# A hybrid decoder trunk on eight cores: gram beats spread, the second inversion moved into the delta rule, keys asked for ahead of an item's own weights

## The chip, the cores and the metric

The kernel runs on the 8 cores of one Trainium2 chip. The time is the device time of the slowest core in microseconds (us). Every core holds the whole sequence's keys and values and computes 256 of the 2048 output rows; no core waits for another. TensorE is called PE below, VectorE DVE, ScalarE ACT, GpSimd POOL and SyncE SP; SP issues nearly all DMAs.

## The reference

One block of a decoder, `x + RMSNorm(Mixer(RMSNorm(x)))`, float32, 2048 rows of 1024 channels. One input projection feeds three branches, whose outputs are gated, projected, merged by sigmoid gates and projected once more:

```python
def reference(x, ...):
    h = rms_norm(x, norm_pre[l])
    proj = jnp.einsum('bld,dn->bln', h, w_in[l])
    y_a = gdn_branch(...)        # gated delta rule, 4 heads of 128, chunked
    y_b = diff_attn_branch(...)  # two softmax maps per head, 4 heads, ALiBi
    y_c = short_conv_branch(...)
    branch_out = jnp.einsum('blkw,kwd->blkd', branches, w_branch[l])
    merged = jnp.sum(gates * branch_out, axis=2)
    out = jnp.einsum('bld,de->ble', merged, w_out[l])
    x = x + rms_norm(out, norm_post[l])
```

The delta rule solves, per chunk of keys, a unit lower triangular system whose matrix comes from the keys' gram products, `lower = strict(k_beta k^T * decay)`, and carries a state from chunk to chunk.

## The kernel before

It goes through four stages, each written out by hand per engine, with semaphores between the engines.

**Units.** `FULL` lists 16 projections of the whole sequence (4 heads each of delta keys k, delta values v, attention keys K, attention values V). A unit is four blocks of 512 rows; a block is 24 matmuls of 512 columns (three per 128 channels, since every operand is split into a high and a low part). Weights come by `load_wide` on SP, ACT makes the high part (`wide_high`), POOL the low one (`wide_low`).

**Beats.** The 32 blocks of the K and V units are called beats (`BEATS`, beats 0 to 15 K, 16 to 31 V). With the delta keys done, work of the delta rule is hung on the beats: from beat `GRAM_FROM` = 2 on, one chunk c of 128 rows per beat. SP loads its keys and decays (`load_gram`, two transfers of 256 KB), PE transposes the keys and takes their gram (L1134 and L1047 after the block's matmuls), ACT and DVE make the coefficients, DVE multiplies (`chunk_low`), and SP stores transposed keys and the lower matrix (two transfers of 256 KB more). The diagonal 32x32 blocks of eight chunks at a time are inverted on DVE: SP loads them (`load_blocks`, four transfers of 128 KB), DVE does 31 row steps (`inverse_rows`, each up to two products and two subtractions, shared out to the beats by `inverse_groups`), ACT turns the result (`invert_turn`), SP stores both (`store_inverse`). The first inversion has beats 15 to 20, the second 23 to 29; both use the same tiles, so the second load waits for the first inversion, and DVE's start of the second for the first one's store. In the last beat DVE copies the low part of the core's own rows (`xo_lo`, L2061), after the second inverse is stored. SP works through the beats in a written order, so whatever it waits for holds up all that stands behind.

**Delta rule.** `OWNS` lists 56 projections of the core's own rows ("own blocks"), with weights by `load_own` (four slots, each asked when the block three before is done), `own_high` on ACT and `own_low` on POOL (for blocks 2 and 4 on DVE). Blocks 0 to 4 are done first, then 16 chunks with two or so blocks in each (`CHUNK_OWNS`). A chunk on PE: pair product, values turned, keys times state, a product Y1, an own block, Tr (L1047 on resid and Tt), a turn, Z2, the other own block, the state's product, Y2. On DVE: v_beta, resid, Tt64, an own block's evacuation, the new state, Tt, the other evacuation. On POOL: k_dec, state_d, the next chunk's pair matrix, two `own_low`. SP loads a chunk two ahead (`load_chunk`).

**Attention and merge.** Eight items (4 heads, two tiles of own rows each), `j` = -1 to 8, interleaved with the remaining own blocks. In iteration j SP stores and loads own weights (`att_owns(j)`), loads the next head's values, and, where t is 1, waits for the scores of item j and loads queries and keys of head h+2 (`load_queries`, `load_keys`: 2 MB of keys, two slots). Then the branches are projected, gated, merged and projected.

The order of SP in attention, before:

```python
for n, o in enumerate(att_owns(j)):
    store_own(o - 1)
    load_own(o + 4)
    ...
if t == 1 and 0 <= h < H - 2:
    sp.wait_ge(A["score"], scores_before(j + 1))
    load_queries(h + 2, h + 3, A["q_rest_ld"])
    load_keys(h + 2)
```

## Time and profile before

| what | value |
|---|---|
| time, median of 3 runs | 863.4 us (862.45 to 865.64) |
| the profiled execution's own time | 861.5 us |
| its span, on the slowest core (core 4) | 859.7 us (other cores from 846.0) |
| PE busy | 813.1 us (95%) |
| DVE, ACT, POOL busy | 480.7, 344.8, 366.1 us |
| DMA queue of SP and ACT's first | 123.31 MB, 52.3% of 16 engines' span |

The span is one core's time from its first to its last instruction; the rest of the execution's time lies around it. A line number names the line of the kernel that issued an instruction; many instructions of DVE, ACT and POOL go through helpers (L1842, L1845, L1434, L921) and are told apart by the tiles that they write and read. In a row of the timeline the columns are the start in us, the time in us, the engine, the line, the operation, out<-in, partitions x elements; "x4" is a merged run of four; in brackets is the time that the engine stood idle before, and what it waited for.

### The profile page before, as it was taken

How to read it: one execution, taken by the hardware profiler on the slowest of the kernel's cores; microseconds unless marked ns; L12 is line 12 of the kernel's file. 1: busy time of each engine (PE TensorE's matmuls, PEld its weight loads, DVE VectorE, ACT ScalarE, POOL GpSimd, SP SyncE). 2: the span in 40 equal slices, each digit the busy share in tenths (PEclk: the TensorE clock that was granted, in tenths of full speed). 3: DMA queues.
4: the chain of work that ended last, by engine and by line, in shares of the span. 5: the costliest groups of instructions: out<-in, count | busy, mean ns of one | idle time of the engine just before them, and what ended most of it. 6: DMA issues, size and time to landing. Idle time of an engine off the chain costs nothing.

```text
span 859.7 us, 13466 instructions; the slowest of 8 cores (846.0 to 859.7 us)
## 1 busy us (share of the span) xinstructions
PE 813.1 (95%) x5077; PEld 708.7 (82%) x5077; DVE 480.7 (56%) x910; ACT 344.8 (40%) x671; POOL 366.1 (43%) x221
## 2 busy tenths in 40 slices
PE   5999999999998799879989999999999989999997
PEld 3677888888887687768889999999999877889995
DVE  5882958655421226737783334554453656574894
ACT  6762213111454455310113243443334545556762
POOL 3781111111332424111156676677655665454720
PEclk9989999999999889999999999999999999999899
DMA  7521232214787998662287668875885858835881
GB/s 197 173 99 49 80 117 70 77 68 97 152 218 182 228 230 204 167 164 89 101 234 192 185 203 216 249 211 158 212 226 182 240 150 224 214 118 173 257 300 50
DMA packets 114256, 145.17 MB, mean 169 GB/s; under 512 B 32336, under 2 KB 80656, under 8 KB 110864
## 3 DMA queue, kind: packets, MB, share of 16 engines
q1 hardware_dynamic: 106048, 123.31, 52.3%
q10 hardware_dynamic: 8144, 21.01, 7.9%
q8 instruction: 41, 0.67, 0.4%
q14 instruction: 23, 0.19, 0.1%
HBM read 107.55 MB, written 36.73 MB: 168 GB/s over the span
## 4 chain that ended last, share of the span: by engine, by line
PE 36%; DMA 5%; DVE 5%; issue 2%; ACT 1%; POOL 1%; SPq 1%; DVEq 0%; ACTq 0%; POOLq 0%
PE bank L1047 9%; PE bank L1041 7%; PE bank L1042 6%; PE bank L1043 6%; DMA k_in<-k_parts 4%; DVE s_buf L1845 2%; PE bank L1293 1%; PE bank L1268 1%; PE bank L1244 1%; PE bank L1316 1%; DVE gated L1842 1%; DMA wb_raw<-w_branch 1%; PE bank L1199 1%; DVE s_buf L2216 1%; PE bank L1331 1%
## 5 line engine op out<-in xcount | busy, mean ns | idle before, releaser
L921 POOL TENSOR_TENSOR w_r<-w_slot,w_r 128x1024 fp32r<-128x1024 f32 x68 | 172.1, 2531 | 232.3 <-ACT w_r L1434 225.9
L1041 PE MATMUL bank<-xT_hi,w_r 128*128 128x512 f32 x512 | 207.5, 405 | 16.1 <-DVE xT_lo L1845 9.4
L1042 PE MATMUL bank<-xT_lo,w_r 128*128 128x512 f32 x512 | 202.6, 396 | 0.0
L1043 PE MATMUL bank<-xT_hi,w_r 128*128 128x512 f32 x512 | 202.6, 396 | 0.0
L1041 PE MATMUL bank<-xo_hi,w_r 128*128 128x256 f32 (+1 forms) x448 | 132.6, 296 | 2.4 <-DVE xo_lo L2061 1.9
L1434 ACT ACTIVATE w_r<-w_slot 128x1024 fp32r<-128x1024 f32 (+1 forms) x74 | 74.6, 1029 | 144.8 <-DMA w_slot<-w_full 89.4
L1041 PEld LDWEIGHTS bank<-xT_hi,w_r 128*128 128x128 f32 x512 | 98.6, 192 | 39.9 <-DVE xT_lo L1845 11.2
L1042 PE MATMUL bank<-xo_lo,w_r 128*128 128x256 f32 (+1 forms) x448 | 127.5, 285 | 0.0
L1043 PE MATMUL bank<-xo_hi,w_r 128*128 128x256 f32 (+1 forms) x448 | 127.3, 284 | 0.0
L1043 PEld LDWEIGHTS bank<-xT_hi,w_r 128*128 128x128 f32 x512 | 98.3, 192 | 21.1
L1042 PEld LDWEIGHTS bank<-xT_lo,w_r 128*128 128x128 f32 x512 | 98.5, 192 | 20.4 <-issue 1.0
L1041 PEld LDWEIGHTS bank<-xo_hi,w_r 128*128 128x128 f32 x448 | 85.8, 191 | 4.9 <-DVE xo_lo L2061 2.3
L1042 PEld LDWEIGHTS bank<-xo_lo,w_r 128*128 128x128 f32 x448 | 85.7, 191 | 0.8 <-issue 0.5
L1043 PEld LDWEIGHTS bank<-xo_hi,w_r 128*128 128x128 f32 x448 | 85.7, 191 | 0.0
L1845 DVE SCALAR_TENSOR_TENSOR stage<-raw,vec,stage 128x2048 f32<-128x2048 f32 x24 | 66.6, 2776 | 0.9
L921 POOL TENSOR_TENSOR raw<-raw,stage 128x512 fp32r<-128x512 f32 x16 | 17.5, 1094 | 81.8 <-ACT stage L1434 81.8
L1842 DVE TENSOR_TENSOR state<-state_d,bank 128x512 f32<-128x512 f32 x14 | 9.6, 688 | 64.3 <-PE bank L1047 64.3
L1842 DVE TENSOR_TENSOR raw<-bank,rs_pre 128x512 f32<-128x512 f32 x36 | 23.9, 685 | 38.4 <-PE bank L1043 34.9
L921 POOL TENSOR_TENSOR pairM<-low,consts 128x512 f32<-128x512 f32 x16 | 21.1, 1316 | 55.8 <-DMA ktok<-ktok_all 55.8
L1845 DVE SCALAR_TENSOR_TENSOR xT_lo<-stage,vec,xT_hi 128x512 fp32r<-128x512 f32 x32 | 40.5, 1320 | 5.1 <-ACT xT_hi L1434 5.1
L1434 ACT ACTIVATE v_new<-bank 128x512 f32<-128x512 f32 x15 | 9.0, 597 | 78.1 <-PE bank L1047 78.1
L2216 DVE CUSTOM_DVE_ANT_0 s_buf<-bank,alibi 128x512 f32<-128x512 f32 x48 | 30.8, 684 | 16.2 <-PE bank L1293 16.1
(229 smaller groups left out, 1460.4 us busy)
## 6 DMA issues: line engine op xcount, KB each, us to landing
w_slot<-w_own SPq DMA_DIRECT2D x56, 512.0 KB, 5.2
kv_saved<-stage ACTq DMA_DIRECT2D x8, 1024.0 KB, 4.2
k_in<-k_parts SPq DMA_DIRECT2D x8, 1024.0 KB, 11.4
w_slot<-w_full SPq DMA_DIRECT2D x14, 512.0 KB, 4.5
stage<-x_pieces SPq DMA_DIRECT2D x6, 1024.0 KB, 5.8
wb_raw<-w_branch SPq DMA_DIRECT2D x24, 256.0 KB, 4.5
kT<-kv_saved SPq DMA_DIRECT2D x16, 256.0 KB, 6.8
dec<-cum_rows SPq DMA_DIRECT2D x16, 256.0 KB, 6.6
```

The lines of the kernel that those rows point to most:

```text
L921: return pool.tensor_tensor(out_, a, b, op)
L1041: pe.matmul(dst, lhs[0], rhs[0], start=first, stop=False)
L1042: pe.matmul(dst, lhs[0], rhs[1], start=False, stop=False)
L1043: return pe.matmul(dst, lhs[1], rhs[0], start=False, stop=last)
L1047: last = pe.matmul(dst[:, h * P:(h + 1) * P], lhs[:, h, :], rhs[:, h, :], start=True, stop=True)
L1199: last = pe.transpose(bank[1][:, h * P:(h + 1) * P], vT[p][:, h, :], ident)
L1244: last = pe.matmul(bank[1][0:HALF, h * HALF:(h + 1) * HALF], low[p][HALF:P, h, 0:HALF], Tt64[p][HALF:P, h, HALF:P], start=True, stop=True)
L1268: last = pe.matmul(bank[2][0:HALF, h * HALF:(h + 1) * HALF], T11[:, h, :], Z2[:, h, :], start=True, stop=True)
L1434: return act.activation(out_, in_, func, **kw)
L1842: return dve.tensor_tensor(out_, a, b, op)
L1845: return dve.scalar_tensor_tensor(out_, a, s, b, op0, op1)
L2216: dve.tensor_tensor_reduce(s_buf[p][:, m, g * R:g * R + w], bank[n % SCORE_BANKS][:, 0:w], alibi[t][:, g * R:g * R + w], 1.0, -3e38, ALU.a ...
```

## The change

Five things move; no matrix product, vector operation or transfer is added or dropped, apart from a second set of the inversion's three tiles in the room of the alibi table.

- `GRAM_AT`: chunks 0 to 7 keep beats 2 to 9; chunk 8 + i has beat 10 + 2i, so the last is at beat 24, not 17.
- The first inversion starts at beat 15 as before and has twelve beats (15 to 26); its turn and store are at beat 27. Its blocks are loaded at the same beats as before.
- The second inversion leaves the beats. SP loads its blocks after the last beat, ahead of the delta rule's first chunk; DVE starts it ahead of chunk 0 and does two groups of rows in each of chunks 0 to 5; ACT turns it and SP stores it in chunk 6, ahead of chunk 8's loads. The alibi table's three loads are in chunks 7 to 9, not 6 to 8.
- SP asks for own weights 0 and 1 at beat 28, not 20. The own rows' copy on DVE waits for the first inverse's store and for the lower matrices' stores.
- In attention, queries and keys of head h+2 are asked for at the head of iteration j, ahead of its own weights.

```diff
-GRAM_FROM = 2
-INV_FROM, INV_BEATS = (15, 23), (6, 7)
-BLOCK_CHUNKS = (BATCH + 2, BATCH + 3, BATCH + 3, BATCH + 4)
+GRAM_AT = [2 + c for c in range(8)] + [10 + 2 * c for c in range(8)]
+INV_FROM, INV_BEATS = 15, 12
+INV_CHUNKS = 6
+BLOCK_BEATS = [GRAM_AT[7] + n for n in (3, 4, 4, 5)]
-ALIBI_CHUNKS = (6, 7, 8)
+ALIBI_CHUNKS = (7, 8, 9)
+def chunk_at(n):
+    return GRAM_AT.index(n) if n in GRAM_AT else -1
...
+        inv_prod = [inv_prod, room("inv_prod1", [P, SUB * SUB])]
+        inv_L = [inv_L, room("inv_L1", [P, SUB, SUB])]
+        inv_Tt = [inv_Tt, room("inv_Tt1", [P, SUB, SUB])]
...
             def load_blocks(b, subs=range(SUBS)):
-                need(sp, C["inv_done"], b)
...
             for n, (u, rb) in enumerate(BEATS):
                 if rb == 0 and u + 1 < len(FULL):
                     load_wide(WIDE.index(u + 1))
-                c = n - GRAM_FROM
-                if 0 < c + 1 < TILES:
-                    load_gram(c + 1)
-                if c in BLOCK_CHUNKS:
-                    load_blocks(0, [s for s in range(SUBS) if BLOCK_CHUNKS[s] == c])
-                if 0 <= c - 1 < TILES:
-                    store_ktok(c - 1)
-                if 0 <= c - 2 < TILES:
-                    store_low(c - 2)
-                if c == TILES + 2:
+                if chunk_at(n + 1) > 0:
+                    load_gram(chunk_at(n + 1))
+                if n in BLOCK_BEATS:
+                    load_blocks(0, [s for s in range(SUBS) if BLOCK_BEATS[s] == n])
+                if chunk_at(n - 1) >= 0:
+                    store_ktok(chunk_at(n - 1))
+                if chunk_at(n - 2) >= 0:
+                    store_low(chunk_at(n - 2))
+                if n == INV_FROM + INV_BEATS:
+                    store_inverse(0)
+                if n == GRAM_AT[-1] + 4:
                     load_own(0)
                     load_own(1)
-                if n == INV_FROM[0] + INV_BEATS[0]:
-                    store_inverse(0)
-                if c - 2 == TILES - 1:
-                    load_blocks(1)
-                if n == INV_FROM[1] + INV_BEATS[1]:
-                    store_inverse(1)
             load_own(2)
             load_own(3)
             full_over(sp)
+            load_blocks(1)
...
+                if c == INV_CHUNKS:
+                    store_inverse(1)
                 if c + 2 < TILES:
                     load_chunk(c + 2)
...
                 h, t = j // OWN_TILES, j % OWN_TILES
+                if t == 1 and 0 <= h < H - 2:
+                    sp.wait_ge(A["score"], scores_before(j + 1))
+                    load_queries(h + 2, h + 3, A["q_rest_ld"])
+                    load_keys(h + 2)
                 for n, o in enumerate(att_owns(j)):
                     store_own(o - 1)
                     load_own(o + 4)
...
-                if t == 1 and 0 <= h < H - 2:
-                    sp.wait_ge(A["score"], scores_before(j + 1))
-                    load_queries(h + 2, h + 3, A["q_rest_ld"])
-                    load_keys(h + 2)
...
+                if c == INV_CHUNKS:
+                    invert_turn(1)
...
             def inverse_start(b):
-                if b:
-                    dve.wait_ge(C["inv_st"], 32 * b)
-                else:
+                if b == 0:
...
                 if n == len(BEATS) - 1:
-                    dve.wait_ge(C["inv_st"], 64)
+                    dve.wait_ge(C["inv_st"], 32)
+                    for p in range(2):
+                        dve.wait_ge(low_st[p], 16 * TILES // 2)
                     dve.wait_ge(xo_done, 2 * OWN_TILES)
...
+            inverse_start(1)
+            groups = inverse_groups(2 * INV_CHUNKS)
             for c in range(TILES + 1):
...
                 if c < TILES and CHUNK_OWNS[c]:
                     take_own(CHUNK_OWNS[c][0])
+                if c < INV_CHUNKS:
+                    inverse_rows(1, groups[2 * c])
                 if 0 <= old < TILES - 1:
                     new_state(old)
...
                     for o in CHUNK_OWNS[c][1:]:
                         take_own(o)
+                if c < INV_CHUNKS:
+                    inverse_rows(1, groups[2 * c + 1])
```

The other engines' loops over the beats take `c = chunk_at(n)` (and `chunk_at(n - 1)`, `chunk_at(n - 2)`) where they had `n - GRAM_FROM`, and the inversion's tiles carry the index of the batch.

## Rows read from the trace of the kernel before

**Rows 1.** Cores: span and mean granted TensorE clock.

```profile
core 4: 859.7 us, clock 0.977
...
core 7: 855.0 us, clock 0.988
```

**Rows 2.** Waits of PE, core 4: us in total, times, longest us.

```profile
PE bank L1134 <- DMA kT<-kv_saved: 10.2, 3, 6.5
...
PE bank L1293 <- DMA k_in<-k_parts: 1.4, 2, 1.0
```

**Rows 3.** Waits of PE, core 7.

```profile
PE bank L1134 <- DMA kT<-kv_saved: 10.0, 3, 4.2
```

**Rows 4.** Tile kT: turning of the keys on PE; ns min/median/max, first and last start.

```profile
L1134 PE MATMUL bank<-consts,kT x64: 270/272/477, 228.6 to 346.8; 128*128 128x128 f32 x64
```

**Rows 5.** Timeline of PE, core 4, beats to chunk 2.

```profile
284.25 1.12 PE L1134 MATMUL bank<-consts,kT 128*128 128x128 f32 x4 [6.51 <-DMA kT<-kv_saved]
...
346.43 0.66 PE L1134 MATMUL bank<-consts,kT 128*128 128x128 f32 x4 [2.53 <-DMA kT<-kv_saved]
...
385.94 0.80 PE L1041 MATMUL bank<-xT_hi,w_r 128*128 128x512 f32 x1 [5.29 <-POOL w_r L921]
...
433.44 0.39 PE L1041 MATMUL bank<-xo_hi,w_r 128*128 128x264 f32 x1 [1.88 <-DVE xo_lo L2061]
...
447.58 0.36 PE L1041 MATMUL bank<-xo_hi,w_r 128*128 128x256 f32 x1 [0.30 <-DVE q_raw L1842]
...
479.41 1.05 PE L1047 MATMUL bank<-resid,Tt 128*128 128x128 f32 x8
```

**Rows 6.** Windows, core 4: us, busy us of PE, PEld, DVE, ACT, POOL, granted clock, DMA share, GB/s.

```profile
290.00:330.00 40.00, 40.00 (x205) 34.18 (x204) 9.44 (x22) 20.77 (x82) 17.44 (x13) 0.93 0.90 229
380.00:390.00 10.00, 4.71 (x13) 3.45 (x12) 0.69 (x1) 2.91 (x2) 2.35 (x1) 0.66 0.96 336
430.00:450.00 20.00, 17.62 (x123) 16.64 (x122) 17.04 (x19) 4.24 (x4) 10.64 (x7) 0.91 0.80 227
```

**Rows 7.** Timeline of SP, core 4.

```profile
371.99 3.32 SPq L726 DMA_DIRECT2D inv_L<-low_all  x4
375.35 1.63 SPq L620 DMA_DIRECT2D w_slot<-w_full  x1
...
689.01 0.33 SPq L672 DMA_DIRECT2D w_slot<-w_own  x1
```

**Rows 8.** Chain that ended last, core 4: start, us, what.

```profile
704.54 15.84 DMA k_in<-k_parts
```

**Rows 9.** Timeline of DVE, core 4, second inversion and chunk 2.

```profile
398.82 2.83 DVE L1842 TENSOR_TENSOR inv_prod<-inv_Tt,inv_L 128x110 f32<-128x110 f32 x2
...
402.54 0.64 DVE L1842 TENSOR_TENSOR inv_prod<-inv_Tt,inv_L 128x126 f32<-128x126 f32 x2
...
406.45 0.68 DVE L1842 TENSOR_TENSOR stage<-bank,rs_pre 128x512 f32<-128x512 f32 x1
...
474.95 0.69 DVE L1842 TENSOR_TENSOR v_beta<-bank,coef 128x512 f32<-128x512 f32 x1 [0.78 <-PE bank L1199]
475.84 1.13 DVE L1845 SCALAR_TENSOR_TENSOR resid<-bank,ab_exp,v_beta 128x128 f32<-128x128 f32 x4 [0.20 <-PE bank L1047]
...
485.37 0.69 DVE L1842 TENSOR_TENSOR state<-state_d,bank 128x512 f32<-128x512 f32 x1 [5.33 <-PE bank L1047]
```

**Rows 10.** Timeline of POOL, core 4, the same stretches and the last beat's end.

```profile
397.99 3.16 POOL L921 TENSOR_TENSOR w_r<-w_slot,w_r 128x1024 fp32r<-128x1024 f32 x1 [12.11 <-ACT w_r L1434]
...
433.50 1.89 POOL L969 MEMSET Ts<- 128x1024 f32 x2 [1.30 <-DVE xo_lo L2061]
...
471.99 4.86 POOL L921 TENSOR_TENSOR w_r<-w_slot,w_r 128x1024 fp32r<-128x1024 f32 x2
...
477.80 1.05 POOL L921 TENSOR_TENSOR state_d<-state,tab_e_last 128x512 f32<-128x512 f32 x1
```

**Rows 11.** Tile inv_L: SP's issues of its loads, ns min/median/max.

```profile
L726 SPq DMA_DIRECT2D inv_L<-low_all x8: 325/610/1722, 306.4 to 374.7; - x8
```

More of the change, by code:

```diff
@@ L952, in _ @@
             for n, (u, rb) in enumerate(BEATS):
-                c = n - GRAM_FROM
-                if 0 <= c < TILES:
+                c = chunk_at(n)
+                if c >= 0:
                     pool.wait_ge(cumB_ld[c % 2], 16 * (c // 2 + 1))
@@ L1126, in _ @@
                 full_block(u, rb)
-                c = n - GRAM_FROM
-                if 0 <= c < TILES:
+                c = chunk_at(n)
+                if c >= 0:
                     pe.wait_ge(kT_ld[c % 2], 16 * (c // 2 + 1))
@@ L1600, in _ @@
                     f(tab["lnss"][:, H * c:H * (c + 1)], cols, ACT.Ln, bias=eps).then_inc(C["ln"], 1)
-                c -= 1
-                if 0 <= c < TILES:
+                c = chunk_at(n - 1)
+                if c >= 0:
                     act.wait_ge(C["logc"], c + 1)
@@ L1611, in _ @@
                     wide_high(WIDE.index(u + 1))
[L1612 removed]
+                if n == INV_FROM + INV_BEATS:
                     invert_turn(0)
[L1614 to L1615 removed]
                 if u == len(FULL) - 1 and rb == 2:
@@ L2001, in inverse_start @@
             def inverse_start(b):
-                if b:
-                    dve.wait_ge(C["inv_st"], 32 * b)
-                else:
+                if b == 0:
                     dve.wait_ge(stored[1], so_far[1])
                     dve.wait_ge(conv_done, CONVS.index(LAST_SECOND) + 1)
-                inverse_step(0, dve.memset(inv_Tt[:, :, :], 0.0))
+                inverse_step(0, dve.memset(inv_Tt[b][:, :, :], 0.0))
                 dve.wait_ge(C["inv_step"], inv_ops[0])
-                inverse_step(0, dve.memset(inv_Tt[:, :, :].rearrange("p c i -> p (c i)")[:, 0::SUB + 1], 1.0))
-                inv_last[1] = inv_ops[0]
+                inverse_step(0, dve.memset(inv_Tt[b][:, :, :].rearrange("p c i -> p (c i)")[:, 0::SUB + 1], 1.0))
+                inv_last[0] = inv_last[1] = inv_ops[0]
             def inverse_rows(b, rows):
@@ L2024, in inverse_rows @@
                         at = half * SUB * SUB // 2
-                        prods[half] = inv_prod[:, at:at + n * rest].rearrange("p (c i) -> p c i", i=rest)
+                        prods[half] = inv_prod[b][:, at:at + n * rest].rearrange("p (c i) -> p c i", i=rest)
                         dve.wait_ge(C["inv_step"], inv_last[half])
-                        inverse_step(half, tt(prods[half], inv_Tt[:, half:j + 1:2, j:j + 1].to_broadcast([P, n, rest]),
-                                              inv_L[:, j + 1:SUB, j:j + 1].rearrange("p i o -> p o i").to_broadcast(
+                        inverse_step(half, tt(prods[half], inv_Tt[b][:, half:j + 1:2, j:j + 1].to_broadcast([P, n, rest]),
+                                              inv_L[b][:, j + 1:SUB, j:j + 1].rearrange("p i o -> p o i").to_broadcast(
                                                   [P, n, rest]), ALU.mult))
@@ L2031, in inverse_rows @@
                         dve.wait_ge(C["inv_step"], inv_last[half])
-                        below = inv_Tt[:, half:j + 1:2, j + 1:SUB]
+                        below = inv_Tt[b][:, half:j + 1:2, j + 1:SUB]
                         inverse_step(half, tt(below, below, prods[half], ALU.subtract))
@@ L2041, in chunk_low @@
                 tt(dec[c % DECS][:, :, :], hp(bank[6 + c % 2]), dec[c % DECS][:, :, :], ALU.mult).then_inc(C["low"], 1)
-            groups = [inverse_groups(n) for n in INV_BEATS]
+            groups = inverse_groups(INV_BEATS)
             for n, (u, rb) in enumerate(BEATS):
-                c = n - GRAM_FROM - 1
-                if 0 <= c < TILES:
+                c = chunk_at(n - 1)
+                if c >= 0:
                     at = slice(H * c, H * (c + 1))
@@ L2063, in _ @@
                 take_block(u, rb)
-                for b in range(len(INV_FROM)):
-                    i = n - INV_FROM[b]
-                    if i == 0:
-                        inverse_start(b)
-                    if 0 <= i < INV_BEATS[b]:
-                        inverse_rows(b, groups[b][i])
+                if n == INV_FROM:
+                    inverse_start(0)
+                if INV_FROM <= n < INV_FROM + INV_BEATS:
+                    inverse_rows(0, groups[n - INV_FROM])
             full_over(dve)
```

25 lines of the change are left out of this document (12 added, 13 removed).

## The prediction

> **What bounds the kernel now.** I read the cores first: the slowest, core 4, has a span of 859.7 us, core 7 one of 855.0 [rows 1]. The profiled execution took 861.5, core 4's span and 1.8 us around it; the median of the runs shown is 863.4, so a sum made against this execution is scaled by 863.4/861.5 = 1.0022. TensorE (PE) is the busiest engine, so I next looked for the places where PE stands, first by what it waited for, then by when.
>
> In the beats (K and V units, with a gram after each of sixteen beats) PE of core 4 waited three times for a gram's keys, 10.2 us in all, and core 7 three times for 10.0 [rows 2, 3]. The sixteen grams take their first and last keys at 228.6 and 346.8 [rows 4]. From 290 to 330 the granted clock is 0.93, which costs 40 x 0.07 = 2.8 us [rows 6]; without that and the waits a beat is (118.2 - 10.2 - 2.8)/15 = 7.0, an estimate. The longest wait, 6.5, stands before 284.25 [rows 5], and (284.25 - 6.5 - 228.6)/7.0 = 7.0, so it is gram 7's. The other two, 3.7 together, come later, the last of them, 2.5, at gram 15. From 290 to 330 the DMA engines are busy 0.90 and move 229 GB/s [rows 6]: the keys are late because the DMA is full at one gram per beat.
>
> At 385.94 PE waits 5.3 us for the split of a unit's weights [rows 5]. The cause is on SP: it waits for the first inversion to end before it may load the second batch of blocks, issues these at 371.99, and only then, at 375.35, asks for that unit's weights [rows 7]. In the 10 us around the wait the granted clock is 0.66, a mean of the levels 2.4 and 1.2 GHz [rows 6]: 10 x 0.34 = 3.4 us more.
>
> At 433.44 PE waits 1.9 for the copy of the own rows, which DVE holds back until the second inverse is stored [rows 5]. From 430 to 450 the clock is 0.91: 20 x 0.09 = 1.8 [rows 6].
>
> In attention PE waits twice for keys, 1.4 us [rows 2]. The chain of waits shows the first of these transfers as 15.84 us from 704.54 on, asked behind an item's own weights [rows 8].
>
> **The change part by part**, for core 4.
>
> *Spread grams.* Grams 0 to 8 keep their beats, 9 to 15 get two beats each; no instruction is added. The 6.5 us at gram 7 stay. The 3.7 after it go, because the four 256 KB transfers that belong to a gram come half as often. Bounds: 0 and -3.7; I take -3.7.
>
> *First inversion over twelve beats, second batch not loaded in between.* SP's wait ahead of the unit's weights goes: -5.3, and the clock's -3.4. Late next is the store of the first inverse at beat 27, which SP waits for before it asks for own weights 0 and 1 (moved from beat 20 to 28); the last unit's weights, asked at beat 24, are ahead of it. I cost this at nothing: ScalarE splits these own weights at beat 30 only, and DVE's load per beat falls. Four of its wider row steps take from 402.54 to 406.45, 0.98 each [rows 9], so two or three of them a beat are 2 to 2.9 us. If that cover is gone, PE waits for own block 0 as long as the inversion runs past beat 27.
>
> *Second inversion out of the beats.* The copy of the own rows no longer waits for it, so the 1.9 go. But the four block loads now stand on SP between the last beat and the first chunk's loads, behind which the weights of own block 4 are asked. The same four took SP 3.32 us in the beats, and one of them 0.61 at the median [rows 7, 11]. Today own block 4 starts at 447.58 [rows 5], 14.1 after PE took up own block 0 and 16.0 after the last beat. With 2.4 to 3.3 of issues ahead, 2.8 in the middle, it starts 14.1 + 2.8 = 16.9 after the last beat: +0.9. The lowered clock, which today runs while that chain is under way and so costs nothing twice, follows the longer wait: +1.8. DVE also zeroes the second tile ahead of chunk 0: one memset, of which GpSimd does two like it in 1.89 [rows 10]: +0.9. Together +3.6. Bounds: -3.7 (the chain to block 4 has slack that I don't see, and both 1.9 and 1.8 are saved) and +6.
>
> *Its rows between the chunks' work.* Twelve groups of two to four rows, 1.6 to 3 us each, two per chunk in chunks 0 to 5. The first of a chunk lies where DVE idles 5.33 us before the state update [rows 9]: nothing. The second runs ahead of v_beta, from 474.95 - 0.78 = 474.17 on. DVE's residual ends at 476.97 and PE takes it at 479.41 [rows 5, 9], so there are 0.78 + 2.44 = 3.2 us of slack, 1.0 beyond a group of 2.2. But GpSimd is then in two splits of own weights, 471.99 to 476.85 [rows 10], and DVE's products read two SBUF tiles, as the splits do. Where they met in the beats, a pair of products took 2.83 instead of 0.64, till just past the split's end at 401.15, and that split 3.16 instead of 2.43 [rows 9, 10]. So a group waits for the split then running, 0.3 to 2.7 us, 1.5 in the middle: 0.5 beyond the slack, six times, +3. Bounds: 0, and 6 x 1.7 = +10 for the longest of these waits. GpSimd's own delay is covered by its idle time before the next chunk's pair product.
>
> The Trainium skill ("SBUF — State Buffer", Who interferes with whom) says that a DVE instruction with two SBUF inputs and a GpSimd instruction that reads SBUF exclude each other, and that the second to issue blocks until the first is done. The trace agrees (2.83 against 0.64).
>
> *Store and turn of the second inverse at chunk 6, alibi a chunk later.* Two SP issues, a ScalarE copy and a wait stand ahead of chunk 8's loads, which are asked two chunks before their use; alibi is read first in attention. Nothing; without that cover, one late landing at chunk 8, some 3 us, as the four issues of [rows 7].
>
> *Keys and queries ahead of the own weights.* They wait for scores that PE has done before SP asks for own weights at 689.01 [rows 7], so the four issues move ahead of that request and hold nothing up; 15.84 us of transfer then end near 705, not 720. Gone: 1.4. The own weights and values asked at 689 queue behind 2 MB of keys, but both are used an item later. Bounds: -3 and +1 (own weights late).
>
> Sum: -3.7 - 8.7 + 3.6 + 3 - 1.4 = -7.2; 861.5 - 7.2 = 854.3, scaled **856.2**. Core 7 has 10.0 us of late keys [rows 3], so it falls below 855.0 as well and does not hold the time up.
>
> **The rivals.** *All hidden* (0.14): own block 4 in time, groups inside the slack. For it: the idle 5.33 and 0.78 of DVE [rows 9]. Then -12.4 - 3.7 - 1.4 = -17.5: 844.0, scaled 845.9.
>
> *The spreading does not do what it says* (0.16): the backlog of grams 0 to 8 makes later keys late all the same. For it: the longest wait comes at gram 7, in the part that is not spread. Against it: half the gram traffic per beat from then on. Sum -3.5: 858.0, scaled 859.9.
>
> *Slower, by the shared port* (0.15): in each of chunks 0 to 5 the second group is kept out not by one GpSimd instruction but by the whole string behind it, both splits, k_dec and state_d, to 478.85 [rows 10]. That is a wait of 4.7, 3.7 beyond the slack, six times 22 in place of 3: 873.3, scaled 875.2. It decides against the change from a wait of 2.7 us per group on (1.7 x 6 = 10.2, what the rest saves). Against it: in the beats the one wait shown ended with one split [rows 9, 10].
>
> **How the numbers follow.** My forecast has 0.55, with 851 to 861 as its own range. A measurement of this kernel can tell about 0.5%, 4.3 us, from no change. Faster by more (under 859.1): 0.47 of the forecast's 0.55, all of the hidden case, 0.05 of the unspread one: 0.66. Within it: 0.08 + 0.11 + 0.03 = 0.22. Slower: 0.12, all from the port. The range of 846 to 867 leaves out most of the port's case and the edge of the hidden one, about 0.18 in all.
>
> **What would show it.** Right: from gram 9 on no idle PE before a gram; none near 385; a wait before own block 4 with a fall of the clock behind it; products of over 2 us in chunks 0 to 5 beside GpSimd's splits; keys for the third head issued near 687. Wrong: late keys at grams 9 to 15; PE idle before its Tr products in chunks 0 to 5 of over 1.7 us each; the first inversion running past beat 27, with own block 0 late.

## The result, and the profile after

The changed kernel takes 870.8 us (866.49 to 892.92, nine runs), the kernel before 865.64 beside it; the ratio is 1.0071, 95% interval 1.005 to 1.0092. It is slower by 0.7%, where 856.2 was forecast. The profiled execution took 870.96. Its cores:

```profile
core 0: 857.7 us, clock 0.988
core 1: 869.2 us, clock 0.977
...
core 4: 855.2 us, clock 0.984
```

Core 4, the slowest before [rows 1], is 4.5 us shorter; core 1 is now the slowest. What PE waited for on core 1 from 405 to 560 (in total, times, longest):

```profile
PE bank L1050 <- DVE q_raw L1851: 10.5, 1, 10.5
PE bank L1056 <- issue: 5.9, 5, 1.7
PE bank L1056 <- DVE resid L1854: 3.6, 1, 3.6
```

The first stands before own block 4, the other two before Tr products. ("issue" names no releaser; the DVE rows below end just ahead of each.) When, on PE's timeline:

```profile
411.63 0.39 PE L1052 MATMUL bank<-xT_hi,w_r 128*128 128x512 f32 x1
411.86 0.28 PE L1050 MATMUL bank<-xo_hi,w_r 128*128 128x264 f32 x1
...
434.14 0.55 PE L1050 MATMUL bank<-xo_hi,w_r 128*128 128x256 f32 x1 [10.52 <-DVE q_raw L1851]
...
459.52 1.65 PE L1056 MATMUL bank<-resid,Tt 128*128 128x128 f32 x8 [3.57 <-DVE resid L1854]
...
489.62 0.91 PE L1056 MATMUL bank<-resid,Tt 128*128 128x128 f32 x6 [1.36 <-issue]
```

The beats went as the change meant them to: the last one ends at 412.0, own block 0 follows at once where core 4 waited 1.9 for xo_lo [rows 5], and no wait near 385 and none for a gram's keys from gram 9 on is left. Then PE stands 10.5 us. Two windows, one that holds this wait and one just behind the next of 3.57, have granted clocks of 0.80 and 0.77, means of the levels 2.4 and 1.2 GHz (columns: busy us of PE, weight loads, DVE, ACT, POOL, then clock, DMA share, GB/s):

```profile
412.00:435.00 23.00, 12.48 (x101) 12.30 (x100) 11.66 (x16) 4.24 (x4) 7.25 (x6) 0.80 0.79 215
...
460.00:475.00 15.00, 15.00 (x110) 14.30 (x109) 8.41 (x28) 3.81 (x6) 6.86 (x4) 0.77 0.32 89
```

The cause of the first is on SP:

```profile
412.05 0.33 SPq L684 DMA_DIRECT2D w_slot<-w_own  x1
412.55 5.89 SPq L737 DMA_DIRECT2D inv_L<-low_all  x4
418.53 2.88 SPq L782 DMA_DIRECT2D vT<-kv_saved  x1
...
423.32 2.73 SPq L800 DMA_DIRECT2D Ts<-diag  x4
426.09 2.12 SPq L684 DMA_DIRECT2D w_slot<-w_own  x4
```

Own weights 4 are asked 14 us after own weights 3. The four block loads alone take 5.89, where [rows 7, 11] gave 3.32 and four times 0.61, and the first issue behind them, 2.88, is held up too. So the split of own weights 4 on DVE comes late, and the evacuation q_raw, for which PE waits, stands on DVE behind it:

```profile
432.43 1.23 DVE L1851 TENSOR_TENSOR w_r<-w_slot,w_r 128x1024 fp32r<-128x1024 f32 x1 [10.50 <-ACT w_r L1443]
```

The second wait is on DVE and POOL. DVE in chunk 0, then in chunk 2 (x2 is a merged pair):

```profile
447.60 2.58 DVE L1851 TENSOR_TENSOR inv_prod<-inv_Tt,inv_L 128x58 f32<-128x58 f32 x2
450.10 3.38 DVE L1851 TENSOR_TENSOR inv_Tt<-inv_Tt,inv_prod 128x58 f32<-128x58 f32 x2
...
458.26 1.12 DVE L1854 SCALAR_TENSOR_TENSOR resid<-bank,ab_exp,v_beta 128x128 f32<-128x128 f32 x4
...
482.79 2.81 DVE L1851 TENSOR_TENSOR inv_prod<-inv_Tt,inv_L 128x136 f32<-128x136 f32 x2
485.52 1.33 DVE L1851 TENSOR_TENSOR inv_Tt<-inv_Tt,inv_prod 128x136 f32<-128x136 f32 x2
486.78 0.70 DVE L1851 TENSOR_TENSOR inv_prod<-inv_Tt,inv_L 128x128 f32<-128x128 f32 x2
487.40 0.48 DVE L1851 TENSOR_TENSOR inv_Tt<-inv_Tt,inv_prod 128x128 f32<-128x128 f32 x2
...
488.40 1.12 DVE L1854 SCALAR_TENSOR_TENSOR resid<-bank,ab_exp,v_beta 128x128 f32<-128x128 f32 x4
```

and POOL:

```profile
447.56 4.88 POOL L930 TENSOR_TENSOR w_r<-w_slot,w_r 128x1024 fp32r<-128x1024 f32 x2 [0.78 <-ACT w_r L1443]
...
479.33 4.87 POOL L930 TENSOR_TENSOR w_r<-w_slot,w_r 128x1024 fp32r<-128x1024 f32 x2
484.17 1.20 POOL L930 TENSOR_TENSOR k_dec<-ktok,tab_k_decay 128x512 f32<-128x512 f32 x1
485.33 1.18 POOL L930 TENSOR_TENSOR state_d<-state,tab_e_last 128x512 f32<-128x512 f32 x1
```

In chunk 2 a pair of products and a pair of subtractions take 2.81 and 1.33; the next pairs, of nearly the same size, take 0.70 and 0.48. The difference, 2.1 + 0.85 = 3.0 us, ends when POOL's string of splits, k_dec and state_d ends, at 486.5. Taken one by one, the first three instructions of these pairs are

```profile
482.79 1.67 DVE L1851 TENSOR_TENSOR inv_prod<-inv_Tt,inv_L 128x136 f32<-128x136 f32 x1
484.38 1.22 DVE L1851 TENSOR_TENSOR inv_prod<-inv_Tt,inv_L 128x119 f32<-128x119 f32 x1
485.52 1.14 DVE L1851 TENSOR_TENSOR inv_Tt<-inv_Tt,inv_prod 128x136 f32<-128x136 f32 x1
```

They end at 484.46, 485.60 and 486.66, each some 0.2 behind one of POOL's: the second split (484.20), k_dec (485.37), state_d (486.51). So DVE is not shut out in one piece; here it gets one instruction in for each of GpSimd's. Resid then ends at 489.52 and PE's wait at 489.62. In chunk 0 the whole first group meets the pair product, two splits, k_dec and state_d and takes from 445.55 to 454.97.

**A table by stage** carries the comparisons below. Each core's PE rows give the ends of the stages: the last block of the beats (counted from the span's start), the start of own block 4, of the first, sixth and eighth chunk's Tr products, of the first attention scores, and the span's end. Each number is the time since the one left of it, median of the eight cores of the profiled execution. The ratio is that of the times of all runs to the kernel before on the same chip, with its interval. For e2, e3, e4 and e9 some cores show a lower granted clock than the others in attention (their last stage is left out) and in many of the timed runs, so their ratios lean high and the stages are the better measure.

| kernel | beats end | own block 4 | 1st Tr | 6th Tr | 8th Tr | scores | end | ratio |
|---|---|---|---|---|---|---|---|---|
| before | 421.1 | 16.4 | 19.9 | 62.8 | 25.2 | 111.9 | 195.3 | 1 |
| changed | 408.4 | 20.5 | 25.0 | 72.4 | 26.0 | 112.4 | 193.5 | 1.0071 (1.005 to 1.0092) |
| e1_own4_first | 410.2 | 12.0 | 30.2 | 72.4 | 25.6 | 112.4 | 193.3 | 1.0065 (1.0035 to 1.0096) |
| e2_no_rows | 409.0 | 21.0 | 21.5 | 63.7 | 26.0 | 112.9 | – | 1.0016 (0.9976 to 1.0055) |
| e3_first_slot | 408.5 | 20.8 | 21.5 | 69.8 | 31.6 | 113.3 | – | 1.0185 (1.0138 to 1.0231) |
| e4_unspread | 415.2 | 20.2 | 24.7 | 72.5 | 25.5 | 112.2 | – | 1.023 (1.0158 to 1.0301) |
| e5_mid_spread | 413.9 | 18.1 | 20.7 | 62.8 | 25.5 | 111.9 | 194.6 | 0.9911 (0.9879 to 0.9944) |
| e6_no_blocks | 408.6 | 15.6 | 21.1 | 62.8 | 27.3 | 111.9 | 193.7 | 0.9893 (0.985 to 0.9936) |
| e7_keys_behind | 408.5 | 21.4 | 25.2 | 72.5 | 25.8 | 113.0 | 195.6 | 1.0112 (1.0058 to 1.0166) |
| e8_blocks_later | 419.2 | 16.6 | 20.8 | 62.8 | 25.3 | 113.1 | 195.4 | 0.9995 (0.9955 to 1.0035) |
| e9_small_splits | 408.3 | 21.0 | 21.7 | 64.9 | 26.4 | 113.1 | – | 1.0024 (0.9968 to 1.008) |
| e10_mid_earlier | 414.2 | 15.9 | 21.2 | 62.8 | 25.2 | 112.2 | 192.5 | 0.9867 (0.9821 to 0.9912) |
| e11_whole_rows | 408.8 | 18.2 | 21.5 | 62.8 | 26.8 | 112.4 | 193.0 | 0.9883 (0.9819 to 0.9946) |
| e12_blocks_behind | 412.4 | 14.7 | 21.7 | 72.9 | 34.1 | 113.0 | 194.5 | – |

The change by its stages: -12.7 in the beats, +4.1, +5.1, +9.6, +0.8 and +0.5 from there to attention, -1.8 in it; in sum +5.6. The ratio makes it 865.64 x 0.0071 = +6.1. Up to the first scores the stages sum to 657.3 before and 664.7 in the changed kernel; the same sum is used below.

### The profile page after: what moved, and what is told of

Same layout as the page of the kernel before. It is cut to its first block, busy times and chain, and to the rows that moved or that the text cites. A ratio compares the mean times of both kernels' runs of the same rounds, so it can differ in the third digit from the quotient of the medians.

```text
span 869.2 us, 13478 instructions; the slowest of 8 cores (852.1 to 869.2 us)
## 1 busy us (share of the span) xinstructions
PE 813.0 (94%) x5077; PEld 709.6 (82%) x5077; DVE 506.1 (58%) x910; ACT 346.3 (40%) x671; POOL 367.3 (42%) x221
## 4 chain that ended last, share of the span: by engine, by line
PE 74%; DMA 8%; DVE 8%; issue 4%; ACT 3%; SPq 3%; POOL 0%; DVEq 0%; ACTq 0%; POOLq 0%
PE bank L1050 18%; PE bank L1052 18%; PE bank L1051 18%; PE bank L1056 9%; DMA low_all<-dec 3%; DVE s_buf L1854 2%; PE bank L1090 2%; DMA w_slot<-w_own 2%; DMA kT<-kv_saved 1%; DMA stage<-x_pieces 1%; PE bank L1325 1%; DVE gated L1851 1%; PE bank L1302 1%; PE bank L1253 1%; DMA diag<-inv_prod 1%
## 5 line engine op out<-in xcount | busy, mean ns | idle before, releaser
L1050 PE MATMUL bank<-xT_hi,w_r 128*128 128x512 f32 x512 | 205.1, 401 | 12.4 <-DVE xT_lo L1854 10.0
L1052 PE MATMUL bank<-xT_hi,w_r 128*128 128x512 f32 x512 | 200.6, 392 | 0.0
L1050 PE MATMUL bank<-xo_hi,w_r 128*128 128x256 f32 (+1 forms) x448 | 134.5, 300 | 10.5 <-DVE q_raw L1851 10.5
L1051 PE MATMUL bank<-xo_lo,w_r 128*128 128x256 f32 (+1 forms) x448 | 129.3, 289 | 0.0
L1052 PE MATMUL bank<-xo_hi,w_r 128*128 128x256 f32 (+1 forms) x448 | 129.1, 288 | 0.0
L1050 PEld LDWEIGHTS bank<-xT_hi,w_r 128*128 128x128 f32 x512 | 97.1, 190 | 35.4 <-DVE xT_lo L1854 11.9
L1052 PEld LDWEIGHTS bank<-xT_hi,w_r 128*128 128x128 f32 x512 | 96.9, 189 | 20.8
L1050 PEld LDWEIGHTS bank<-xo_hi,w_r 128*128 128x128 f32 x448 | 87.9, 196 | 12.6 <-DVE w_r L1851 10.7
L1051 PEld LDWEIGHTS bank<-xo_lo,w_r 128*128 128x128 f32 x448 | 87.7, 196 | 0.9 <-issue 0.5
L1052 PEld LDWEIGHTS bank<-xo_hi,w_r 128*128 128x128 f32 x448 | 87.6, 195 | 0.0
L930 POOL TENSOR_TENSOR pairM<-low,consts 128x512 f32<-128x512 f32 x16 | 24.7, 1546 | 68.7 <-DMA ktok<-ktok_all 68.7
L1851 DVE TENSOR_TENSOR inv_prod<-inv_Tt,inv_L 128x110 f32<-128x110 f32 (+35 forms) x122 | 50.1, 450 | 0.2
L930 POOL TENSOR_TENSOR raw<-raw,stage 128x512 fp32r<-128x512 f32 x16 | 17.5, 1092 | 73.2 <-ACT stage L1443 73.2
L1854 DVE SCALAR_TENSOR_TENSOR xT_lo<-stage,vec,xT_hi 128x512 fp32r<-128x512 f32 x32 | 44.2, 1437 | 1.4 <-ACT xT_hi L1443 1.4
```

The costliest lines, as they stand in the source:

```text
L930: return pool.tensor_tensor(out_, a, b, op)
L1050: pe.matmul(dst, lhs[0], rhs[0], start=first, stop=False)
L1051: pe.matmul(dst, lhs[0], rhs[1], start=False, stop=False)
L1052: return pe.matmul(dst, lhs[1], rhs[0], start=False, stop=last)
L1851: return dve.tensor_tensor(out_, a, b, op)
L1854: return dve.scalar_tensor_tensor(out_, a, s, b, op0, op1)
```

## The experiments

**What the rows and the loads cost.** First the second inversion's row steps were left out, then its loads as well:

```diff
-                    inverse_rows(1, groups[2 * c])
+                    inverse_rows(1, [g for g in groups[2 * c] if g == SUB - 2])
...
-                    inverse_rows(1, groups[2 * c + 1])
+                    inverse_rows(1, [g for g in groups[2 * c + 1] if g == SUB - 2])
```

> The changed kernel (870.8) without 30 of the second inversion's 31 row steps, so that the diagonal blocks of chunks 8 to 15 are not inverted; its loads, its zeroing, the last row step, turn and store stay. Theory (half to two thirds of what is given back is DVE's row steps meeting GpSimd in chunks 0 to 5): no wait of 3.5 us ahead of the first Tr products and none of 1 to 1.8 in the chunks after, nor the clock's fall there; from the first to the sixth Tr products 63 us as before, not 72; 856 to 860. The wait ahead of own block 4 stays at 7 to 11. Rival (the handover alone gives the time back, the row steps only fill waits that are there for another reason): 868 to 871.

The first Tr products come 3.5 us sooner after own block 4, the sixth 8.7 sooner after the first: the rows cost 12.2. The wait before own block 4 stays (21.0). The ratio of 1.0016 makes 861.1 into 862.5, above the 856 to 860 expected, but the stages are those of the theory: up to the scores they sum to 654.1, 10.6 below the changed kernel. The rival's 868 falls.

```diff
             full_over(sp)
-            load_blocks(1)
...
-                    inverse_rows(1, groups[2 * c])
...
-                    inverse_rows(1, groups[2 * c + 1])
...
```

> The changed kernel without the second inversion's four block loads and all its row steps (chunks 8 to 15 get no inverted diagonal blocks); zeroing, turn and store stay. Set against the run without row steps, which kept the loads, it prices the loads alone. Theory (own block 4 is late because its weights stand behind these slow issues): own block 4 starts 14 to 16 us after the last beat, not 19 to 22, PE's wait ahead of it falls to 2 to 4, the cores are 4 to 6 us shorter than without the rows alone. Rival (the faster beats end into a DMA that is full, and the first chunk's loads and weights are late by themselves): own block 4 still 18 to 21 after the last beat, cores within 2 us.

Own block 4 starts 15.6 after the last beat, not 21.0: the loads cost 5.4, as the theory had it. Without loads and rows the change would have been worth 1.1%, 854.2 us in these runs. The same bytes in long pieces were put back into that kernel:

```diff
+            for s in range(SUBS):
+                sp.dma_start(inv_L[1][s * SUB:(s + 1) * SUB, :, :].rearrange("p i j -> p (i j)"),
+                             low_all[BATCH + s, 0:2].rearrange("h (a i) j -> (h a) (i j)", a=SUB // 2)).then_inc(C["inv_ld"], 16)
```

> The kernel without block loads and row steps (854.2), with four loads of the same 512 KB put back in the same place of SP's order, but of 4 KB pieces, not of 128 bytes (other numbers of the same array; chunks 8 to 15 get no inverted diagonal blocks). Theory (the loads cost 7 to 8 us because thousands of 128-byte pieces hold SP's issues and the DMA engines up): own block 4 again 14 to 17 us after the last beat, within 2 us of the kernel without loads. Rival (it is the place in SP's order, or the bytes, whatever the pieces): own block 4 18 to 22 after the last beat, 5 to 8 us above the kernel without loads.

Own block 4 starts after 18.2: half way, and in the rival's range. On SP (core 1):

```profile
412.48 0.33 SPq L684 DMA_DIRECT2D w_slot<-w_own  x1
412.98 1.89 SPq L776 DMA_DIRECT2D inv_L<-low_all  x4
414.97 0.74 SPq L786 DMA_DIRECT2D vT<-kv_saved  x1
...
423.01 3.01 SPq L684 DMA_DIRECT2D w_slot<-w_own  x4
```

The four issues take 1.89, not 5.89, but own weights 4 are still asked 10.5 after own weights 3. Of 5.4 us some 2.8 belong to the short pieces and 2.6 to the bytes and the place; neither theory holds alone, and the ratios of the two runs do not differ beyond their intervals, so that in time the split of the 5.4 is not shown.

**Is it the port?** GpSimd's splits in chunks 0 to 5 cut to one eighth, the row steps whole; ScalarE copies the other seven eighths (its lines are left out here):

```diff
+                    k = 1 if FIRST_OWNS + 2 <= o < FIRST_OWNS + 2 + 2 * INV_CHUNKS else KT
-                    tt(as_r(own_raw[o % 4])[:, :, :], own_raw[o % 4][:, :, :],
+                    tt(as_r(own_raw[o % 4])[:, 0:k, :], own_raw[o % 4][:, 0:k, :],
...
```

> The changed kernel with its second inversion whole, but GpSimd's splits of own weights 7 to 18 (those of chunks 0 to 5) cut to one eighth, some 0.3 us each instead of 2.4; ScalarE copies the other seven eighths in place, so the low parts of these weights are not the true ones. Theory (the row steps cost time because they and these splits keep each other out; DVE's own load is no problem): the waits ahead of the Tr products in chunks 1 to 6 go or fall under 0.5, the first to sixth Tr products take 63 to 65 us, not 72, and the cores are 9 to 13 us shorter than the changed kernel's. Rival (DVE is simply late, its rows being in front of v_beta and resid whatever GpSimd does): waits of 1 to 1.8 stay in each chunk, at most 4 us gained.

From the first to the sixth Tr products it is 64.9 us, to 0.1 on every core, at a clock of 1.00; up to the scores the stages sum to 655.4, 9.3 below the changed kernel, as the theory had it. PE's waits from 405 to 560 on core 1:

```profile
PE bank L1051 <- DVE q_raw L1857: 10.7, 1, 10.7
PE bank L1057 <- ACT Z L1444: 1.5, 2, 1.2
PE bank L1057 <- DVE resid L1860: 0.5, 1, 0.5
```

and the window between those products, in the changed kernel and here (busy PE, weight loads, DVE, ACT, POOL, clock, DMA share, GB/s):

```profile
459.50:532.40 72.90, 66.99 (x561) 63.55 (x561) 56.92 (x149) 22.04 (x33) 44.16 (x24) 0.95 0.58 157
```

```profile
454.50:519.60 65.10, 63.38 (x561) 60.65 (x561) 47.83 (x149) 31.39 (x43) 27.39 (x25) 1.00 0.66 177
```

The same 149 DVE instructions are busy 9.1 us less: the time that an instruction is kept out counts as busy. So (25.0 - 21.7) + (72.4 - 64.9) = 10.8 of the rows' 12.2 us are DVE and GpSimd keeping each other out, and DVE being late by itself is at most the rest. This is shown for the splits; that it is a shared port no run shows. That is what the Trainium skill ("SBUF — State Buffer", Who interferes with whom) says. By that rule one side is kept out for a whole instruction of the other, and the trace agrees (the first product of chunk 2 ends 0.26 behind the split).

**Rows where DVE seemed idle.** One group in each of chunks 1 to 6, in the first place only:

```diff
-            groups = inverse_groups(2 * INV_CHUNKS)
+            groups = inverse_groups(INV_CHUNKS)
...
-                if c < INV_CHUNKS:
-                    inverse_rows(1, groups[2 * c])
+                if 1 <= c <= INV_CHUNKS:
+                    inverse_rows(1, groups[c - 1])
...
-                if c < INV_CHUNKS:
-                    inverse_rows(1, groups[2 * c + 1])
```

> The changed kernel (870.8) with the second inversion's rows in six groups, not twelve, each in the first of the two places (ahead of the new state) of chunks 1 to 6; nothing in chunk 0 and nothing ahead of v_beta. Theory (the second place is what costs, since DVE is there in GpSimd's string of two splits, k_dec and state_d, with PE's Tr products waiting for it; the first has 5 us of idle DVE): the waits ahead of the Tr products go, up to 1 us of the state update each may come, 858 to 863. Rival (the row steps meet GpSimd wherever they are, the first place too, as pair products of over 2 us there would show): 866 to 871.

The rival holds: up to the scores the stages sum to 665.5, where the changed kernel has 664.7. (The ratio, 1.0185, is that of two runs alone.) The first Tr products lose their wait (21.5), but the stages up to chunk 8 cost 69.8 + 31.6 - 88.0 = 13.4. A bad chunk and a good one on DVE (core 1):

```profile
469.11 3.91 DVE L1851 TENSOR_TENSOR inv_prod<-inv_Tt,inv_L 128x110 f32<-128x110 f32 x2
472.95 2.60 DVE L1851 TENSOR_TENSOR inv_Tt<-inv_Tt,inv_prod 128x110 f32<-128x110 f32 x2
...
478.14 0.68 DVE L1851 TENSOR_TENSOR state<-state_d,bank 128x512 f32<-128x512 f32 x1
...
511.64 0.60 DVE L1851 TENSOR_TENSOR inv_prod<-inv_Tt,inv_L 128x110 f32<-128x110 f32 x2
512.16 0.44 DVE L1851 TENSOR_TENSOR inv_Tt<-inv_Tt,inv_prod 128x110 f32<-128x110 f32 x2
```

and POOL in the good one:

```profile
511.77 4.49 POOL L930 TENSOR_TENSOR pairM<-low,consts 128x512 f32<-128x512 f32 x1 [1.57 <-DMA ktok<-ktok_all]
```

The same shape takes 3.91 and 2.60 beside the pair product and the splits, 0.60 and 0.44 where DVE was there first; then it is GpSimd's pair product that takes 4.49, otherwise 1.27. It ends at 516.26, 1.1 behind the last of DVE's row steps (515.13), so here it got in only when DVE's string was over. The idle time of DVE is GpSimd's time: a place is free only if both engines are.

**The place on SP.** Own weights 4 ahead of the block loads:

```diff
             full_over(sp)
+            load_own(4)
             load_blocks(1)
...
             load_chunk(0)
-            load_own(4)
```

> The changed kernel (870.8), with SP asking for own weights 4 ahead of the second batch's four block loads, not behind them and the first chunk's loads; nothing else moves. Theory (the time is given back in two places: own block 4's weights stand on SP behind twelve slow issues, and DVE's inversion rows meet GpSimd in the first chunks): own weights 4 are asked for about 10 us earlier, PE's wait ahead of own block 4 falls from 7 to 11 us to under 3 and most of the clock's fall with it, so 863 to 866. Rival (the transfers themselves are late, the DMA being full at the end of the beats, or the next late thing is the first chunk's loads and takes the wait's place): 869 to 872.

Own block 4 comes 8.5 us sooner, as the theory had it, but the first Tr products after it 5.2 later. PE on core 1:

```profile
424.57 0.36 PE L1050 MATMUL bank<-xo_hi,w_r 128*128 128x256 f32 x1 [0.87 <-DVE q_raw L1851]
...
433.97 0.77 PE L1056 MATMUL bank<-Ts,pairM 128*128 128x128 f32 x2 [6.31 <-POOL pairM L930]
```

The wait turned up at chunk 0's loads, which still stand behind the blocks, as in the rival: 3.3 us net by the stages, and by its ratio no difference from the changed kernel that its interval can tell. So everything was put ahead of the blocks, with the rows a chunk later:

```diff
             full_over(sp)
-            load_blocks(1)
...
             load_chunk(1)
+            load_blocks(1)
...
-                if c < INV_CHUNKS:
-                    inverse_rows(1, groups[2 * c])
+                if 1 <= c <= INV_CHUNKS:
+                    inverse_rows(1, groups[2 * c - 2])
...
+                    inverse_rows(1, groups[2 * c - 1])
```

> The changed kernel (870.8) with the second batch's block loads issued behind the first two chunks' loads and own weights 4 to 7, and with the row steps a chunk later, in both places of chunks 1 to 6. Nothing is left out. Theory (the loads cost what they do by their place ahead of the first chunk; the row steps cost about the same wherever both places are used): own block 4 15 to 17 us after the last beat instead of 19 to 23, no wait of 3.5 us ahead of the first Tr products, so the first Tr products 37 to 39 after the last beat instead of 43 to 48; from there to chunk 8 the rows cost 10 to 13 as before; 862 to 866, still not faster than the kernel before. Rival (the bytes and pieces hold the queue wherever they are, and the wait turns up at the weights of own blocks 8 and on): own block 4 in time, but first to sixth Tr products 75 us or more, 868 to 872.

The first Tr products start 36.4 us after the last beat, as before (36.3), not 45.5: the handover's loss is one of place, as the theory said (own block 4 itself comes after 14.7; the rest is that chunk 0 has no rows now). But from there to chunk 8 it costs 72.9 + 34.1 - 88.0 = 19.0 instead of 10 to 13. The excess is in the stage that holds chunk 6 (34.1). On core 1, ACT and then PE:

```profile
533.00 1.96 ACT L1443 ACTIVATE inv_prod<-inv_Tt 128x1024 f32<-128x1024 f32 x1 [7.87 <-DVEq L2043]
534.87 0.58 ACT L1443 ACTIVATE Z<-bank 128x512 f32<-128x512 f32 x1
...
535.50 2.08 PE L1056 MATMUL bank<-Z,Ts 128*128 128x128 f32 x8 [3.82 <-ACT Z L1443]
```

The rows were moved a chunk later, but the turn was left in chunk 6: ACT waits there for DVE's last rows, and Z, which PE needs, stands behind the turn. In the changed kernel ACT takes up the turn without a wait, at 536.66. So this run does not price the rows alone. The time, 867.9 and 876.9 beside a median of 862.2, is above the theory's 862 to 866 and too few for an interval; the rival's 75 us up to the sixth Tr products did not come either (72.9).

**The beats.** Grams back to one per beat in the changed kernel, and, in the kernel before, the block loads alone moved on SP:

```diff
-GRAM_AT = [2 + c for c in range(8)] + [10 + 2 * c for c in range(8)]
+GRAM_AT = [2 + c for c in range(16)]
```

> The changed kernel (870.8) with one gram in each beat from 2 to 17, as in the kernel before, everything else as changed. Theory (spreading is what makes the beats end 5 to 19 us earlier: fewer 256 KB transfers per beat, so no late keys, and no clock that falls after them): waits for keys come back at grams 9 to 15 and the last beat ends 4 to 10 us later, 874 to 880. Rival (the beats gain from the second inversion's loads and row steps that left them, spreading itself does nothing): the last beat ends as in the changed kernel, 869 to 872.

The beats end 6.8 later, with six waits for keys on core 5:

```profile
PE bank L1143 <- DMA kT<-kv_saved: 10.6, 6, 3.7
```

Spreading is worth 6.8 us, and up to the scores the stages sum to 670.3, 5.6 above the changed kernel. That puts the time at some 876, within the theory's 874 to 880; the ratio, 1.023, would put it at 881.

```diff
-                if c - 2 == TILES - 1:
+                if n == INV_FROM[0] + INV_BEATS[0]:
                     load_blocks(1)
```

> The kernel before with one edit: SP issues the second batch's block loads at beat 21, behind the next unit's weights, not at beat 19 ahead of them. Theory (the 5.3 us wait near 385 and the fall of the clock after it come from SP waiting there for the first inversion, and could have been had without moving the inversion): that wait and that fall go on the slow cores, 855 to 859 beside 861. Rival (only few cores had that wait, others are slow by late keys, so the slowest stays): 860 to 862.

My theory falls. The wait for the unit's weights is gone, the beats end 1.9 sooner at most, and the time is the same (0.9995). What is left are the keys, late as before (5.2 us a core in the mean, 4.9 in the kernel before). On core 2:

```profile
PE bank L1134 <- DMA kT<-kv_saved: 8.5, 4, 3.7
```

**The keys in attention**, put back behind the own weights in the changed kernel:

```diff
                 h, t = j // OWN_TILES, j % OWN_TILES
-                if t == 1 and 0 <= h < H - 2:
-                    sp.wait_ge(A["score"], scores_before(j + 1))
-                    load_queries(h + 2, h + 3, A["q_rest_ld"])
-                    load_keys(h + 2)
...
+                if t == 1 and 0 <= h < H - 2:
+                    sp.wait_ge(A["score"], scores_before(j + 1))
+                    load_queries(h + 2, h + 3, A["q_rest_ld"])
+                    load_keys(h + 2)
             store_own(N_OWN - 1)
```

> The changed kernel with queries and keys of head h+2 asked for behind an item's own weights, as in the kernel before. Theory (the earlier keys are worth what the waits for them were, 1.4 us): PE's waits for keys come back, 0.5 to 2 us per core, 870 to 873. Rival (a page's rule is not needed here: transfers shift but nothing waits): no difference, or up to 1 us faster because own weights come earlier.

Attention takes 195.6, not 193.5: the earlier keys are worth 2.1 us. PE waits for keys on all eight cores here, 0.9 to 4.4 us, in the changed kernel on one, 1.3; and all kernels of the table with keys first have 192.5 to 194.6 in this stage, those with keys behind 195.3 to 195.6. The whole time (1.0112 against 1.0071) fits, but its interval could not tell it alone.

**A version that beats both.** The kernel before with its second inversion in the beats and one set of tiles, the grams half spread so that it still has room there, and the keys first:

```diff
-GRAM_FROM = 2
-INV_FROM, INV_BEATS = (15, 23), (6, 7)
+GRAM_AT = [2, 3, 4, 5, 6, 7, 8, 9, 10, 11, 13, 14, 16, 17, 19, 20]
+INV_FROM, INV_BEATS = (15, 24), (6, 6)
...
-                if c - 2 == TILES - 1:
+                if n == GRAM_AT[-1] + 3:
                     load_blocks(1)
```

> The kernel before with grams 9 to 15 at beats 11, 13, 14, 16, 17, 19 and 20, the second batch's block loads at beat 23 and its rows in beats 24 to 29 (the first inversion as before in 15 to 20), and keys ahead of the own weights in attention; one set of tiles, nothing of the inversion in the delta rule. Theory (the gain is in spreading the grams and in SP not waiting for the first inversion; the loss is all from the second inversion having left the beats): last beat 407 to 414 on all cores, own block 4 14 to 16 after it, 63 us from the first to the sixth Tr products, cores some 8 us below those of before; 850 to 856 beside 861 for the kernel before on the same chip. Rival (one and a half beats per gram are not enough, or rows at 4.5 us per beat and the late copy of the own rows hold PE): 859 to 865.

0.9911, 856.1 us, at the upper edge of the 850 to 856 expected: beats end 7.2 sooner, and 62.8 to the sixth Tr products. Two things missed: four cores end their beats after 414 (up to 418.5), and own block 4 comes 18.1 after the last beat, not 14 to 16. PE still waits some 3 us before own block 0, for the copy behind the second inverse's store. So everything a beat earlier:

```diff
-GRAM_AT = [2, 3, 4, 5, 6, 7, 8, 9, 10, 11, 13, 14, 16, 17, 19, 20]
-INV_FROM, INV_BEATS = (15, 24), (6, 6)
+GRAM_AT = [2, 3, 4, 5, 6, 7, 8, 9, 10, 11, 13, 14, 15, 17, 18, 19]
+INV_FROM, INV_BEATS = (15, 23), (6, 6)
```

> The kernel of the half spread grams (856.1, 0.991 of before) with grams 12 to 15 at beats 15, 17, 18, 19 and the second inversion a beat earlier, 23 to 28, so that its store is issued at beat 29 and the copy of the own rows need not wait for it. Theory (the 2.8 to 3.6 us that PE still waits there for own block 0, and the fall of the clock after it, go): 853 to 855 beside 861 to 863 for the kernel before, a ratio of 0.985 to 0.991. Rival (closer grams bring late keys back, or the blocks are loaded just as late): 855 to 858.

0.9867, 853.2 us: 1.3% below the kernel before and 2% below the changed one, as the theory had it. The wait for the copy is gone on five cores and 0.2 on a sixth, but still 2.1 and 4.8 on cores 3 and 7. Its slowest core's longest waits for keys and before own block 4:

```profile
PE bank L1138 <- DMA kT<-kv_saved: 5.7, 3, 4.2
...
PE bank L1045 <- DVE q_raw L1846: 4.5, 1, 4.5
```

and between the first and sixth Tr products, with nothing of the inversion there, DVE is busy 23.55 us where the changed kernel has 56.92:

```profile
454.80:517.60 62.80, 62.80 (x563) 60.47 (x562) 23.55 (x52) 21.95 (x33) 40.12 (x25) 1.00 0.70 189
```

## Why the prediction was wrong, point by point

Forecast was a sum of -7.2, and the stages give +5.6. Of the 12.8 between them, 9.2 lie in the rows between the chunks and 1.8 in the handover; the beats came out at their sum by luck.

**Spread grams: -3.7 forecast, -6.8 measured** (e4), beyond the bound of -3.7. The mechanism was right. The bound took one core's waits after gram 7 and left gram 7's wait and the clock as they were; in the changed kernel that wait is 3.0 on core 1 and none on four cores. PE's waits for keys are 5.1 us a core in e4 and 1.3 in the changed kernel; what else makes up the 6.8 was not taken apart.

**SP's block loads out of the beats: -8.7 forecast, nothing measurable** (e8). This step failed. The wait of 5.3 was real, but it was read on the slowest core of one execution; cores 0, 3 and 7 of the same execution had 2.7, 2.3 and 1.2 there, and four cores none of over 1. With it gone, the keys are late as before, and the beats end 1.9 sooner at most. The beats' sum, 12.4 with the copy left aside, came out at 12.7 all the same, by luck: 6.8 from spreading, and 5.9 from the second inversion having left the beats, of which SP's order is at most 1.9. Of the 5.9, PE's waits in the beats show 2.1 (8.0 us a core before, 5.9 in e4: 1.4 less for the unit's weights, 0.7 less for DVE's product, the rest small); the other 3.8 stay open.

**The handover: +3.6 forecast, +5.4 measured** (e6). The two stages around own block 4 are about 9 longer; 3.5 of that are rows in chunk 0 (e2) and belong to the next point, 5.4 the loads. The mechanism was the one forecast, SP's issues ahead of own weights 4; the term was mis-sized, near the upper bound of 6. Issue times were carried over from the beats (2.4 to 3.3), where they were 5.9 here (6.48 in e1), and the issue behind them, held up to 2.9, was not counted. For the same bytes in long pieces the issues took 1.89 (e11). The Trainium skill ("DMA: Bandwidth & Descriptors", Why small descriptors are slow (HBM only)) says that in the transfer itself every packet carries a fixed overhead. That is another thing than SP's issue time, and the trace does not show it here: from issue to landing the loads take 5.9 us in short pieces and 6.8 in long ones.

**Rows between the chunks: +3 forecast, +12.2 measured** (e2), above the bound of 10. Here the prediction failed most. "The first lies where DVE idles: nothing" was wrong in chunk 0, where that group took 9.4 us, and in e3, where such places alone cost 13.4. In chunks 1 to 4 (core 1) DVE did get through in the first place, but GpSimd's pair product beside it took up to 3.36 us. "A group waits for the split then running, 1.5" was wrong too: in chunk 2 it waited 3.0, to the end of the string with k_dec and state_d, which is the mechanism of the third rival; 10.8 of the 12.2 go with GpSimd's splits (e9). That rival was right about the mechanism and the sign; its 22 us were too much, since PE's waits from chunk 2 on were 1.3 to 1.7 and not 3.7.

**Store and turn in chunk 6: nothing forecast, +0.8** up to the eighth Tr products; the wait that stays there, 0.8 on core 1, is for the loads of Ts. Without rows the stage is 0.8 longer than before (e2), without rows and loads 2.1 (e6), there with waits for Ts of up to 2.0. What of it the store ahead of these loads costs was not tested.

**Keys: -1.4 forecast, -2.1 measured** (e7), by the mechanism forecast.

Of the signs named, all of the first list were seen (for the third head's keys, 694.3 on core 1, whose attention runs later), and of the second list one in part: waits of over 1.7 before Tr products, in the first chunk (3.57) and barely in one more (1.74). The hidden case would not have come true either: with the loads and rows left out altogether (e6) the gain is 1.1%, 9.2 us, and not 17.5.

## What to carry to other kernels

Idle time of one engine is no free place for work that excludes another engine: look for time in which both are idle, and add up the busy time of both per period. A queue's issue time is a property of the stretch, not of the instruction: where the queue is full, price the issues by what stands ahead of them and ask for the next stage's first operand before anything that is needed later. When work moves to a later place, what waits for its end must move too, or it holds its own engine up. A wait read on one core of one execution should be looked up on all of them before it becomes a term.

## What the runs showed of the hardware

- Two engines that exclude each other can both lose: DVE's pair takes 3.91 instead of 0.60 where GpSimd came first, GpSimd's product 4.49 instead of 1.27 where DVE did. It is not even. All 231 row steps of over 0.9 us in the changed kernel and e3 end within 0.3 behind an instruction of GpSimd's, so DVE gets in after each of these. But of the 79 pair products of over 1.7 us in the changed kernel, e3, e9 and e12, 70 ended with no row step of DVE's left behind them; only 9 got in midway. In e9 the row steps, beside splits of 0.47, still pushed that product to 2.0 to 3.1.
- Four loads of 128-byte pieces held SP for 5.89 us, the same bytes in 4 KB pieces for 1.89.
- In each pair of cores (0 and 1, 2 and 3, and so on) one is some 9 us shorter, which one changes from run to run: with the kernel before the median of the shorter is 847.5 and of the longer 856.8, over the runs that count in the ratios, with the changed one 855.9 and 864.8. The time is that of the longer ones. Why one is shorter no run shows.
